# Reading attention queries and keys in place, with one-instruction mask and maximum and paired row-half scores

## What was changed

It does five things. (1) Queries are scaled when they are evicted from the projection (A on ScalarE, C on VectorE) and are read by the score matmul where they lie; the staging buffers and their activations go. (2) A's queries and keys are written by residue at the eviction, so that groups 1 and 2 read 128 or 256 neighbouring tokens; an eviction of 1092 columns becomes one of 64, one of 304 and one of 720. The matmul's three column chunks become 368, 360 and 360 so that the residues fit them. (3) Keys of the odd head of a pair go to a tile of their own, `k_odd`, with zeros on the other 64 partitions, so C, whose score matmul contracts 128 partitions, selects its head by the keys; C's weights are reordered for that. A's keys are now evicted by VectorE, five instructions to a tile. (4) In A the two scores of a step contract 64 partitions each, rows 0 to 63 and 64 to 127, into banks `k % 2` and `5 + k % 2`. (5) Mask, maximum and C's sink minimum are one instruction a head (`tensor_tensor_reduce`) in place of two or three a step; the loops over tiles are unrolled.

```diff
-                        pe.wait_ge(q_ready, n_q.add())
-                        m = n_mask.add()
-                        late(s_masked, m - 2)
+                        m = n_max.add()
+                        late(max_made, m - 2)
+                        kt = k if heads == H_A else k // 4
                         for hh in range(2):
-                            h = 2 * k + hh
-                            kt = h // 2 if per_kv == 1 else h // 8
-                            mm = pe.matmul(psum[:, k % 2, hh * 256:hh * 256 + nk * P], staged[:, h, :], K[:, kt],
+                            first = at - (nk - 1) * P
+                            rows = slice(64 * hh, 64 * hh + 64) if heads == H_A else slice(0, P)
+                            K = (keys[rows, kt, bass.ds(SAMPLE + first, nk * P)], KODD[rows, kt, bass.ds(first, nk * P)])[hh]
+                            mm = pe.matmul(psum[:, score_bank(heads, k, hh), hh * 256:hh * 256 + nk * P], XA[rows, k, bass.ds(SAMPLE + at, P)], K,
                                            start=True, stop=True)
...
-                def stage(i, k):
...
+            def take_queries(g):
+                for k in range(4):
+                    u.wait(act, k % 2 == 1)
+                    s = k % 2
+                    act.activation(XA[:, k, 0:SAMPLE], psum[:, 3 * s, 0:SAMPLE], ACT.Copy, scale=HEAD_DIM ** -0.5)
+                    for dst, src in order_pieces(g, XA[:, k, SAMPLE:PADS], s, slice(0, P)):
+                        mm = act.activation(dst, src, ACT.Copy, scale=HEAD_DIM ** -0.5)
+                    mm.then_inc(free[s], 1)
...
-                        dve.tensor_tensor(out, psum[:, k % 2, :].rearrange("p (h c) -> p h c", h=2)[:, :, 0:nk * P],
-                                          m.unsqueeze(1).broadcast_to([P, 2, nk * P]), ALU.add).then_inc(s_masked, 1)
-                        if k == 0 and before:
-                            sums_done(done)
-                        dve.wait_ge(s_masked, n_mk.add())
-                        red = dve.tensor_reduce(stat[:, 2 * k:2 * k + 2], out, AX, ALU.max, negate=True)
-                        if heads == H_C:
-                            step(red)
-                            red = dve.tensor_tensor(stat[:, 2 * k:2 * k + 2], stat[:, 2 * k:2 * k + 2],
-                                                    nsink[:, 2 * k:2 * k + 2], ALU.min)
+                        for hh in range(2):
+                            h, o = 2 * k + hh, (k % 2) * 512 + hh * 256
+                            red = dve.tensor_tensor_reduce(sm[:, o:o + nk * P], psum[:, score_bank(heads, k, hh), hh * 256:hh * 256 + nk * P], m, -1.0,
+                                                           nsink[:, h:h + 1] if heads == H_C else NO_MIN, ALU.add, ALU.min,
+                                                           most(n)[:, h:h + 1])
                         red.then_inc(max_made, 1)
+                        if k == 1 and before:
+                            sums_done(n - 1, n_exp.at - 2)
...
+            def take_keys(g):
+                if g:
+                    dve.wait_ge(out_done, OUT_G[g - 1])
+                    dve.wait_ge(kept, 32 * g)
+                for k in range(4):
+                    u.wait(dve, k % 2 == 1)
+                    s = k % 2
+                    dve.tensor_copy(XA[:, 4 + k, 0:SAMPLE], psum[:, 3 * s, 0:SAMPLE])
+                    for rows, K in ((slice(0, 64), XA[0:64, 4 + k, SAMPLE:PADS]), (slice(64, P), KODD[64:P, k, :])):
+                        for dst, src in order_pieces(g, K, s, rows):
+                            ins = dve.tensor_copy(dst, src)
+                    ins.then_inc(free[s], 1)
...
-                        dve.tensor_tensor(chunked(XA[:, m, :]), UNIT[m % 2], chunked(rs[:, :]), ALU.mult).then_inc(free[m % 2], 1)
+                        dve.scalar_tensor_tensor(chunked(XA[:, m, :]), UNIT[m % 2], HEAD_DIM ** -0.5, chunked(rs[:, :]),
+                                                 ALU.mult, ALU.mult).then_inc(free[m % 2], 1)
```

More of the change, by code:

```diff
@@ L39 @@
 SLOT = 2 * T
+CUTS = (0, 368, 728, 1088)
 FF_BLOCKS = 16
@@ L42 @@
 ROW = 528
+NO_MIN = 3e38
 GAINS = ("pre_mix", "post_mix", "pre_ffn", "post_ffn", "ple")
@@ L149, in build @@
         nsink = sb("nsink", 17)
+        inv_s = sb("inv_s", 16)
         s5k = sb("s5k", 3 * ST)
-        (_, tmp, rs, sq2, rst, side_lo, _, side_hi, q_st, sm, pr, pt, o_st, stat, vs_new, ks_new, sstat, og_in, c_w, ca_e, t_e, xt3, t_tab, h0, st_o, sx,
+        k_odd = sb("k_odd", 4 * SEQ)
+        (_, tmp, rs, sq2, rst, side_lo, _, side_hi, sm, pr, pt, o_st, stat, vs_new, ks_new, sstat, og_in, c_w, ca_e, t_e, xt3, t_tab, h0, st_o, sx,
          ktc_sb, cm_sb, vc_in) = region(
@@ L209, in build @@
         dve_own, act_own = sem("dve_own"), sem("act_own")
-        q_ready, s_mm, s_masked, max_made, exp_made = (sem(n) for n in ("q_ready", "s_mm", "s_masked", "max_made", "exp_made"))
+        s_mm, max_made, exp_made = (sem(n) for n in ("s_mm", "max_made", "exp_made"))
         pt_mm, pt_taken, pv_mm, o_made, o_out = (sem(n) for n in ("pt_mm", "pt_taken", "pv_mm", "o_made", "o_out"))
@@ L266, in chunked, with token_cols, score_bank, query_block @@
             return ap.rearrange("p (c n) -> p c n", c=3)
[L269 to L283, removed]
+        def token_cols(t):
+            return lambda x: x[:, :, bass.ds(SAMPLE + t * P, P)]
+        def score_bank(heads, k, hh):
+            return k % 2 + (5 * hh if heads == H_A else 0)
+        def query_block(g, i):
+            return 2 * i[0] + i[1] if g == 1 else i
+        def order_pieces(g, dst, s, rows):
+            r = (1, 4, 8)[g]
+            n = (CUTS[1] - SAMPLE) // r
+            D = dst.rearrange("p (r n) -> p r n", r=r)
+            return ((D[:, :, 0:n], psum[rows, 3 * s, SAMPLE:CUTS[1]].rearrange("p (n r) -> p r n", r=r)),
+                    (D[:, :, n:].rearrange("p r (c n) -> p r c n", c=2),
+                     psum[rows, 3 * s + 1:3 * s + 3, 0:CUTS[2] - CUTS[1]].rearrange("p c (n r) -> p r c n", r=r)))
         def value_tile(g, i):
             return 2 * i[0] + i[1] if g == 1 else i
+        def every_tile(g, tile):
+            nk = 2 - g // 2
+            names = [(r, h) for r in range(4) for h in range(2)] if g == 1 else range(8)
+            widths = [1, 2] * 4 if g == 1 else [1] + [nk] * 7
+            every = list(zip(names, widths))
+            for n, (i, width) in enumerate(every):
+                tile(n, i, width, every[n - 1] if n else None, every[n + 1] if n < 7 else None)
         def over_tiles(eng, g, per_tile, tile):
@@ L453, in _ @@
                 units.all_free(sp)
-                store(a["okp"][g], XA[:, 4:8, PADS - w:PADS])
+                r = (1, 4, 8)[g]
+                for K, rows in ((XA[:, 4:8, SAMPLE:PADS], slice(0, 64)), (KODD, slice(64, P))):
+                    src = K[rows].rearrange("p j (r n) -> p j r n", r=r)[:, :, :, (SEQ - w) // r:]
+                    dst = a["okp"][g][rows].rearrange("p j (r n) -> p j r n", r=r)
+                    for j in range(4):
+                        store(dst[:, j], src[:, j])
                 store(a["oks_new"][g], XA[:, 4:8, 0:SAMPLE])
@@ L625, in _ @@
                     sp.wait_ge(free[1], UNITS_AT[W_VC + 1] // 2)
-                    store(a["okc_p"], KCT[:, :, PADS - ROWS_C:PADS])
+                    store(a["okc_p"][0:64], KCT[0:64, :, PADS - ROWS_C:PADS])
+                    store(a["okc_p"][64:P], KODD[64:P, 0:2, SEQ - ROWS_C:SEQ])
                     store(a["ovc_p"], VC[:, 7, :])
@@ L678, in _ @@
             sqm, rms, lo, added, tsq = Count(sq_made), Count(sums_read), Count(lo_made), Count(part_added), Count(tail_sq)
-            n_q, n_s, n_mask, n_exp, n_ptt, n_pt, n_pv, n_o = (
-                Count(s) for s in (q_ready, s_mm, s_masked, exp_made, pt_taken, pt_mm, pv_mm, o_made))
+            n_max, n_exp, n_ptt, n_pv, n_o = (Count(s) for s in (max_made, exp_made, pt_taken, pv_mm, o_made))
             def late(sem_, value):
@@ L766, in features @@
             def features(slot, XH, XL, kcs=KC, n_units=2, done=1, arriving=False, arriving_from=0, after={}, midway={},
-                         kcs_used=False):
+                         kcs_used=False, cuts=None):
                 WH, WL = halves(slot, kcs)
+                cuts = cuts or (0, CH, 2 * CH, T)
                 for m in range(n_units):
@@ L782, in features @@
                             for c in range(3):
-                                mm = pe.matmul(UNIT[s][:, c, :], w[:, kc, cols], x[:, kc, c * CH:(c + 1) * CH],
-                                               start=first, stop=last)
+                                mm = pe.matmul(psum[:, 3 * s + c, 0:cuts[c + 1] - cuts[c]], w[:, kc, cols],
+                                               x[:, kc, cuts[c]:cuts[c + 1]], start=first, stop=last)
                         if kcs_used and m == n_units - 1 and kc < kcs - 1:
@@ L802, in values @@
                     u.free[s].add()
```

(133 more changed lines are left out.)

28 lines of the change are left out of this document (11 added, 17 removed).

## What the kernel has to compute

```python
def banded_attn(q, k, v, n_steps):           # prompt: blocks of 128 queries
    qb = ...                                 # (n, nb, 128, kv, rep, 64)
    kb, vb = key_blocks(k), key_blocks(v)    # the previous and the own block: 256 keys
    s = jnp.einsum('nbqgrd,nbkgd->nbgrqk', qb, kb) * (hd ** -0.5)
    valid = (dist >= 0) & (dist <= n_steps) & (kabs >= 0)
    pexp, m, l = _masked_softmax_parts(s, valid[None, :, None, None])
    o = jnp.einsum('nbgrqk,nbkgd->nbqgrd', pexp, vb)
    ...
def dilated_prompt(q, k, v, dilation, n_steps):   # A: tokens of one residue form a sequence
    o, m, l = banded_attn(split(q), split(k), split(v), n_steps)
# A combines the three groups by exp(m - max m); C divides by l and the sink's term
```

## Baseline

| | us |
|---|---|
| time, median of 3 | 3509.83 (3509.45 to 3509.99) |
| span of the profiled execution | 3500.4 |
| PE, DVE, ACT, POOL busy | 3269.5, 1397.4, 917.7, 781.9 |
| A, group 0: from the first staging to the first matmul of the next slot | 269.2 to 342.1 |
| A, group 1: the same | 490.6 to 571.5 |
| A, group 2: from the first staging to the last output's end | 720.0 to 788.3 |
| C: from the first staging to the start of the last tile's output | 2221.6 to 2384.4 |
| chain that ended last | PE 82%, DVE 8%, ACT 5%, issue 3%, DMA 2% |

### One profiled run, no edit

One profiled execution on the slowest core, in us unless ns is written; L12 is line 12 of the kernel. 1 busy time (PEld: TensorE's weight loads), 2 busy tenths in 40 slices (PEclk: granted clock), 3 DMA queues, 4 the chain that ended last, 5 costly groups with the idle time before them and its releaser, 6 DMA issues.

```text
span 3500.4 us, 50527 instructions
## 1 busy us (share of the span) xinstructions
PE 3269.5 (93%) x21025; PEld 3139.5 (90%) x21025; DVE 1397.4 (40%) x1857; ACT 917.7 (26%) x1880; POOL 781.9 (22%) x226
## 2 busy tenths in 40 slices
PE   5999999985799999999999899897989999999998
PEld 4998988983598999999999799886979999999988
DVE  7625012034735433333334561473363333333364
ACT  3107044071244211110012530592240011110151
POOL 2220220200012222322323123100222322322311
PEclk8999999987899999999999999997999999999999
DMA  2321320348520222222223121002112222112411
GB/s 109 117 77 46 120 93 32 114 165 354 222 103 26 103 87 99 99 86 99 96 100 140 39 90 52 31 0 85 39 77 84 83 70 77 61 67 83 167 39 64
DMA packets 78921, 323.61 MB, mean 92 GB/s; under 512 B 17656, under 2 KB 31160, under 8 KB 55352
## 3 DMA queue, kind: packets, MB, share of 16 engines
q1 hardware_dynamic: 78792, 321.77, 25.3%
HBM read 272.57 MB, written 107.59 MB: 109 GB/s over the span
## 4 chain that ended last, share of the span: by engine, by line
PE 82%; DVE 8%; ACT 5%; issue 3%; DMA 2%; ACTq 0%; SPq 0%; DVEq 0%
PE psum L783 63%; PE psum L808 6%; PE psum L855 3%; PE psum L721 2%; PE psum L880 2%; DMA v_sb<-in_v_seen 1%; PE psum L755 1%; PE psum L866 1%; ACT pr L1314 1%; DVE xa L1746 1%; ACT q_st L1299 1%; DVE rs L1693 1%; DVE xa L1754 1%; DVE h_hi L1723 1%; DVE h_lo L1683 0%
## 5 line engine op out<-in xcount | busy, mean ns | idle before, releaser
L652 POOL CAST w_hi<-w_raw 128x2184 fp32r<-128x2184 f32 x109 | 222.3, 2039 | 2640.4 <-PE psum L783 1971.5
L783 PE MATMUL psum<-h_hi,w_hi 128*128 128x364 f32 x2832 | 628.3, 331 | 12.4 <-DVE tmp L2254 6.8
L783 PE MATMUL psum<-h_lo,w_hi 128*128 128x364 f32 x2544 | 564.6, 330 | 5.9 <-DVE h_hi L1723 5.9
L654 POOL TENSOR_TENSOR w_lo<-w_raw,w_hi 128x2184 fp32r<-128x2184 f32 x109 | 545.5, 5005 | 8.7
L783 PE MATMUL psum<-h_hi,w_lo 128*128 128x364 f32 x2304 | 509.9, 330 | 0.0
L783 PEld LDWEIGHTS psum<-h_hi,w_hi 128*128 128x128 f32 x2832 | 495.6, 190 | 13.4 <-DVE tmp L2254 7.4
L2270 DVE TENSOR_TENSOR xa<-xa,psum 128x1092 f32<-128x1092 f32 x256 | 330.8, 1292 | 382.3 <-PE psum L783 382.1
L783 PEld LDWEIGHTS psum<-h_lo,w_hi 128*128 128x128 f32 x2544 | 442.4, 189 | 6.4 <-DVE h_hi L1723 6.2
L1605 ACT ACTIVATE tmp<-tmp 128x1092 f32<-128x1092 f32 x64 | 71.6, 1118 | 1258.2 <-DVE tmp L2254 1258.2
L783 PEld LDWEIGHTS psum<-h_hi,w_lo 128*128 128x128 f32 x2304 | 400.8, 189 | 0.0
L783 PE MATMUL psum<-hid_hi,w_hi 128*128 128x364 f32 x1536 | 338.9, 329 | 3.4 <-DVE xa L2270 3.4
(11 more groups left out here) (317 smaller groups left out, 4337.3 us busy)
## 6 DMA issues: line engine op xcount, KB each, us to landing
w_raw<-in_wall SPq DMA_DIRECT2D x111, 1092.0 KB, 5.0
kt_sb<-in_kt_seen SPq DMA_DIRECT2D x8, 2304.0 KB, 11.9
va<-in_v_seen SPq DMA_DIRECT2D x8, 1152.0 KB, 13.4
v_sb<-in_v_seen SPq DMA_DIRECT2D x8, 1152.0 KB, 13.5
x_keep<-xa SPq DMA_DIRECT2D x2, 4368.0 KB, 11.8
xd_late<-x_keep SPq DMA_DIRECT2D x2, 4368.0 KB, 14.1
out_oks<-in_kt_seen SPq DMA_DIRECT2D x8, 1024.0 KB
out_oks<-in_kt_rest SPq DMA_DIRECT2D x8, 1024.0 KB
```

Of the source, the lines that this page charges most:

```text
L652: pool.tensor_copy(high[:, :], w_raw[:, :]).then_inc(hi_made, 1)
L654: pool.tensor_tensor(low[:, :], w_raw[:, :], high[:, :].bitcast(F32), ALU.subtract).then_inc(split, 1)
L783: mm = pe.matmul(UNIT[s][:, c, :], w[:, kc, cols], x[:, kc, c * CH:(c + 1) * CH], start=first, stop=last)
```

## Measured

The edit cost 0.88% of the run time.

The changed kernel takes 3541.69 us (median; 3516.35 to 3556.05) against 3509.91 us, a ratio of 1.0088 with a 95% interval of 1.0060 to 1.0116: slower by 0.9%. The kernel before spans 10 us from its fastest to its slowest run here, the changed one 40 us. The profiled execution spans 3532.1 us.

What follows compares the result with a forecast made beforehand. TensorE and ScalarE together were taken to limit attention. Gains of 13, 28 and 23 us in A's groups, 16 and 3 in C, less 5 for evictions, were summed to 78, kept as 72: 3438 us, between 3408 and 3472.

Steps and rivals of the forecast that it cites:

- lost overlap and a lower clock: Whole kernel: the allowance for which the forecast kept 72 us of the 78 us summed gain.
- a step of about 1.75 us: A's attention: a two-block step on either engine, with scores halved from 0.92 to 0.46 us.
- the key evictions in pieces: A's groups: five-piece key evictions, on the path once a group, add about 5 us.
- 53 forecast: A's second group: 32 steps to about 53 us from 81, 28 off.
- 45 forecast: A's third group: to about 45 us from 68, 23 off.
- the sample loads: A's third group: loads for the sample stage may take back some of the 23 us gain; no size given.
- 16 forecast: C's attention: 56 steps by 0.25 us, and less start, 16 us off.
- The strongest rival to a gain: A and C: each mask-and-maximum instruction takes 1.4 us, VectorE 3.1 us a step, kernel about 3570 us; slower 0.04.

## Afterwards

### Why the prediction was wrong

**The main cause.** The change gives the two scores of a step (two heads of one tile) half of the array's rows each. With that one part undone the kernel takes 3454.5 us, 1.7% less than before the change; with it, 3541.7. Nearly all of these 87 us are TensorE's clock in A's three groups (69 of the 75 us between the two profiled executions lie there): the changed kernel runs the first group at a granted clock of 0.50, half of 2.4 GHz, from its first score until some 4 us before its end, a step over two key blocks takes 3.80 us in place of 2.20, and the group 112.9 us in place of 72.9. Two things make it. TensorE pauses for 2.9 us ahead of the first score of each group, and the clock falls there. And the paired steps that follow do not bring it back for nearly 110 us in the first group, nearly 40 in the second and to the end in the third, although TensorE shows as busy in all of nearly every 10 us. With pairs kept and the pause filled by matmuls that nothing reads, the paired steps run at 1.00 through two groups and the kernel takes 3468.9 us; with the pause left in and full-row scores the clock is back within 10 us. In the kernel with the filled pause, TensorE stood for 4.4 us behind a store inside the third group, and the same followed: 0.50 to the group's end.

The Trainium skill says, in "TensorE: Matmul & The Clock Gate", part 1, "What's actually happening", that "the default state is throttled, and activity releases the throttle"; the trace agrees with the fall in a pause, and with the return for full-row steps, but a TensorE shown as busy throughout was not released here with paired steps. The runs decide.

**The step that failed.** The prediction worked out all three groups of A with durations at the full clock, and kept 6 us (78 less 72) for "lost overlap and a lower clock". Its rows had shown the risk: in the third group the clock was 0.83 before the change, with TensorE not full. The change then made TensorE's steps thinner and lengthened the pause ahead of the first group from 2.1 us, at which the clock had stayed at 1.00, to 2.9 (VectorE's five evictions of a key tile take 2.7 us, ScalarE's one took 1.09), and the prediction did not ask at which clock a group would enter its steps and whether it would get back. In place of the 6 us kept, filling the pause alone was worth 3541.7 - 3468.9 = 73 us.

**The gain of the pair was also mis-sized.** The prediction took the scores of a step from 0.92 to 0.46 us and left the rest as it was, for a step of about 1.75 us. At the full clock the pair takes 0.63 us, and the transposes behind it 0.59 in place of 0.44: a step of 2.06 against 2.20, so 0.14 us in place of 0.45. The first group takes 67.2 us with pairs and the pause filled, 68.7 with full rows. So pairing had about 1.5 us to give in that group, against 44 us that it lost there (112.9 less 68.7). The halving was taken from the row-half products of the S5 set-up, where 32 of them follow each other in 1.92 us; in attention a pair stands alone between full-row work, which may be why it gains less.

The Trainium skill, in "TensorEngine Tiling (Array Packing)", "Key Properties", says that a change of tiling mode drains TensorE. The trace agrees: with pairs and the pause filled, 0.33 us pass without a weight load between a pair and the transposes behind it, and at most 0.03 between full-row scores and theirs.

**The start of the first group.** The prediction charged 5 us for the key evictions in pieces, over three groups. The first score alone came 12.8 us later than before, at 282.8 us in place of 270.0. VectorE stood for 47 us at a store of the S5 set-up, then did two memsets of 3.5 us, and the key units waited behind them, and TensorE behind the key units for 6.3 us. With the wait moved behind the first evictions, and full rows, the first score starts at 273.1 us; with full rows alone at 282.0. Of the 3.1 us that remain, 2.8 lie ahead of the S5 products, which start at 162.7 us in place of 159.9. None of the five parts of the change lies ahead of them, and in the other changed kernels they start at 161.2 to 163.6 us; the reason stays open.

**What was right.** ScalarE without staging and contiguous operands pay. With full rows the second group takes 56.9 us (53 forecast, 80.9 before) and the third 56.7 (45 forecast, 68.3 before). Part of the third group's miss is a wait of 8.1 us of TensorE behind a store of outputs: it took 8.6 us, where the median of these stores is 2.1, and was issued within 1.1 us of a weight load and of the first load of the sample stage. The prediction had said that the sample loads may take some back; that they slowed this store is not shown. C, which keeps full rows, went from 162.8 to 141.0 us, 22 off for 16 forecast, at a clock of 1.00 and with TensorE busy in 60.0 of 60 us. The strongest rival to a gain, 1.4 us for each mask-and-maximum instruction, fell: it takes 0.42 us in A and 0.48 in C, and 0.08 for its accumulator read. That rival gave a slower kernel, but by the wrong mechanism.

**What stays open.** Paired steps brought the level back in the second group and not in the first or third; what made the difference is not shown. Nor was it tried whether pairs with a pause as short as before the change would have kept the level. The stretch from A's third group to C is 7.5 us longer in the changed kernel, and 2 us longer with full rows; the reason is not known. The spread of the changed kernel, 3516 to 3556 us, goes with its mean granted clock (0.946 in the fastest execution, 0.931 in the slowest), so the moment at which the level returns probably differs from run to run; the trace shows one execution.

### What to carry to other kernels

A cheaper instruction mix for TensorE can cost more than it saves where a stretch begins with a pause: read the granted clock of every stretch, before and after, and ask what will bring the level back once a wait has let it fall. Where the operand's other rows are free anyway (zeros that lie there), full-row matmuls cost 0.14 us a step at the full clock here, and the kernel was 87 us faster with them. And a wait placed early in an engine's program is paid by everything behind it, so place it at the first instruction that needs it.

### What the runs showed of the hardware

Two score matmuls in row halves do overlap: the second starts 0.01 us after the first. The pair nonetheless saves only 0.29 of 0.92 us at the full clock, and half of that is lost in the transposes behind it (0.59 us in place of 0.44). The clock stood at 0.50 for nearly 110 us in which TensorE showed as busy throughout, and a kernel can get faster by added work: a full-row score that nothing reads, in every step, made the changed kernel 24 us faster, from 3541.7 to 3517.2.
